# Two head-norm roots instead of one behind a recurrence, and two norm statistics moved one dense piece later, in a two-block float32 kernel

## The chip, the cores and the metric

One Trainium2 chip, one of its cores. The metric is the device time in microseconds (us) of one execution of the whole program.

## What is computed

A sequence of 512 tokens of width 1024 goes through two blocks in float32. The first block is a convolution and dilated-attention mixer, a gated feed-forward of width 2816 ("ffn") and a gated projection of a side input ("ple"). The second is a mixer with two kinds of recurrence over four heads each, and a second feed-forward. The change touches one norm in each of three places:

```python
h = rmsnorm(x, g_ffn[i])                      # ffn of block one: root over x**2
gate = causal_dwconv3(h @ w_gate[i], ...)
...
ple_gate = sigmoid(rmsnorm(x, g_ple[i]) @ w_ple_gate[i])
x = x + ple_gate * (p[i] @ w_ple_proj[i])
...
def head_rms_norm(y, g):                      # per head of 128 columns
    y = y * lax.rsqrt(jnp.mean(y * y, axis=-1, keepdims=True) + EPS)
    return y * g
y_a = sigmoid(a_o) * head_rms_norm(h_fw + h_bw, mlstm_norm)
y = concatenate([y_a, y_b], axis=-1)
return matmul(y, w_out)
```

## The kernel before

The program is written out per engine: each engine runs its own list of instructions in the order in which the code stands, and semaphores (`s_...`) tie them together. Nothing is reordered by a scheduler.

Weights come in units of 128x1024 float32 through six slots (`NS`). SyncE loads a unit into `RAW`, GpSimd splits it into a high part `WH` and the rest `WL`, and TensorE computes each float32 product as three matmuls of the high and low parts (`mm3`, lines 465 to 467). A dense column unit (`col_unit`) is eight k-tiles, 24 matmuls of 128x512. Activations are split in the same way, the high part on ScalarE and the low part on VectorE.

A norm works like this. ScalarE squares the eight tiles of x, VectorE adds them into `ACC`, TensorE multiplies `ACC` by a constant matrix (`statistic`, line 527, its sum is spread over all partitions), ScalarE takes the square root (`norm_root`, line 1219), VectorE the reciprocal `RS` (`norm_reciprocal`, line 1779). The matmuls on x itself do not wait for the root, which is only multiplied in when VectorE reads their PSUM banks. In the first feed-forward, `chunk(c)` is a gate unit (w = 0) and an up unit (w = 1) into one of `FB` = 3 pairs of banks; `statistic` stands between the two units of chunk 1. In "ple", eight output tiles of six matmuls each (`m`) are computed for the projection and copied to `PP` by ScalarE, with `statistic("ple")` behind tile m = 3; ScalarE takes the root behind its fourth copy. Then come the eight gate units, whose banks VectorE reads with `RS`.

The second mixer ends as follows. For step n = 0 to 15 (head h = n // 4, tile j = n % 4) TensorE runs `lstm_scores(n)` (lines 1063 to 1065) and `lstm_mix(n - 1)` (line 1082), VectorE `exponents(n)` (line 2281) and `weighted(n - 1)` (line 2291), and ScalarE exponentials. At some n, VectorE also finishes a head: `state_out(h)` (denominators, lines 2303 to 2317), `state_sum(h)` (line 2323, four instructions that write the head's `YM`), `state_squares(h)` (squares at 2242, their sum at 2243, and at its end the product with the opened output gate at 2333). ScalarE's `scaled_states(h)` comes between `state_out` and `state_sum`. Heads 0 and 1 are finished within the recurrence, 2 and 3 behind it. Then ScalarE takes one root over all sixteen columns of `MSS` (line 1715), VectorE its reciprocal (line 2390), and `gated(h)` (line 2267) multiplies a head by it. TensorE turns each normed head (`turn_output`, line 1115), ScalarE writes its high half `YH` (`high_turned`, line 1644) and VectorE its low half `YL` (`low_turned`, line 2349).

Those turns stand inside the output projection. TensorE goes over the k-tiles in the order

```python
order = (4, 5, 6, 7, 0, 1, 2, 3)
for q, k in enumerate(order):
    if 3 <= q < 7:
        turn_output(H2 + q - 3)
    if k >= H2: pe.wait_ge(s_y2p, k - H2 + 1)
    else:       pe.wait_ge(s_y2l, k + 1)      # low half of head k
```

with twelve matmuls for each k. Tiles 4 to 7 come from the other recurrence; their low halves are written by GpSimd (line 454) once VectorE has issued the last exponents (`s_ad`). GpSimd then waits for all four `gated` (`s_ym`) before it splits the next weight units.

Of the kernel before, what the change touches and what calls it, by code (L numbers as in the profile page):

```python
# [18 lines left out]
ACT = mybir.ActivationFunctionType  # L19
# [3 lines left out]
NT = T // P  # L23
# [8 lines left out]
H2 = 4  # L32
DV = 128
# [71 lines left out]
def build(nc, dram, out):  # L105

    ctx = ExitStack()
    with ctx:
# [26 lines left out]
        TMP = put("TMP", [P, 4, T], F32)  # L135
# [88 lines left out]
        def sem(name):  # L224
            return ctx.enter_context(nc.semaphore(name))
# [114 lines left out]
        def state(h, m):  # L340
            if h == H2 - 1:
# [18 lines left out]
        (s_sel, s_row, s_rw8, s_gabs, s_stk, s_stt, s_cols, s_dup, s_msk, s_gpr, s_lax, s_xg, s_lm) = (  # L360
            sem(f"s_{w}") for w in ("sel", "row", "rw8", "gabs", "stk", "stt", "cols", "dup", "msk", "gpr", "lax",
                                      "xg", "lm"))
        s_vb, s_aof, s_dd, s_ee, s_lv, s_gs, s_gb, s_sad, s_sao, s_go, s_oc, s_ybq = (
            sem(f"s_{w}") for w in ("vb", "aof", "dd", "ee", "lv", "gs", "gb", "sad", "sao", "go", "oc", "ybq"))
        s_apad, s_a1, s_a3, s_aqk, s_br, s_va, s_zero = (
            sem(f"s_{w}") for w in ("apad", "a1", "a3", "aqk", "br", "va", "zero"))
        s_bc, s_ms2, s_ad, s_w, s_sw, s_mo, s_hb, s_hf, s_hst, s_gn, s_y2t, s_y2h, s_y2l = (
            sem(f"s_{w}") for w in ("bc", "ms2", "ad", "w", "sw", "mo", "hb", "hf", "hst", "gn", "y2t",
                                      "y2h", "y2l"))
# [93 lines left out]
        def _(pe):  # L463
# [344 lines left out]
            def ffn(f, norm):  # L808
                S, u0 = FS[f], UNITS[f][0]

                def chunk(c, each=None, root=None):

                    for w, s in enumerate((S["pad"], S["up"])):
                        u = u0 + 2 * c + w
                        ready(u)
                        wait(pe, s, 0, 1, c - FB + 1)
                        col_unit(u, pb[2 * (c % FB) + w], AH, AL, each).then_inc(s_used, 1)
                        if root is not None and w == 0:
                            statistic(root)


                if f == "ffn2":
                    pe.wait_ge(s_mix, DK)
                    side_by_side(u0, range(4), AH, AL, (s_gh[norm], s_gl[norm]), {DK - 1: lambda: statistic(norm)})
                else:
                    ge(pe, s_x["ffn"], 4)
                    chunk(0, s_gl[norm])
                    chunk(1, None, norm)
                for c in range(2, FC):
                    chunk(c)  # L830
# [27 lines left out]
            for m in range(DK):  # L858
                u = UNITS["pproj"][0] + m // 4
                ready(u)  # L860
                if m >= 4:
                    pe.wait_ge(s_pp, m - 3)
                ins = col_tiles(u, range(2 * (m % 4), 2 * (m % 4) + 2), range(2), pb[PBANK[m % 4]], PH, PL)
                if m % 4 == 3:
                    ins.then_inc(s_used, 1)
                else:
                    ins.then_inc(s_ppj, 1)
                if m == 3:
                    statistic("ple")
            for m in range(DK):  # L870
                u = UNITS["pgate"][0] + m
# [228 lines left out]
            def turn_output(n):  # L1100

                if n < H2:
                    pe.wait_ge(s_ybr, n + 1)
                    pe.wait_ge(s_brr, H2)
                    if n == 1:
                        pe.wait_ge(s_bcc, 2 * H2)
                    if n == 3:
                        pe.wait_ge(s_yg, 1)
                else:
                    pe.wait_ge(s_ym, n - H2 + 1)  # L1110
                    pe.wait_ge(s_num, 3 * (H2 - 1))
                    pe.wait_ge(s_yg, H2)
                src = YB[:, n, :] if n < H2 else YM[:, n - H2, :]
                for i in range(NT):
                    ins = nc.tensor.transpose(pb[TBANK[n]][:, tokens(i)], src[:, tokens(i)], IDENT)
                ins.then_inc(s_y2t, 1)
# [73 lines left out]
        def _(act):  # L1190
# [455 lines left out]
            def stabilisers_copied(h):  # L1646
                act.wait_ge(s_bc, h + 1)
                if h == 0:
                    act.wait_ge(s_sad, 2 * NT)
                if h >= 2:  # L1650
                    act.wait_ge(s_ad, 2 * NT * (h - 1))
                    act.wait_ge(s_w, 2 * NT * (h - 1))
                for d in range(2):
                    A(STAB[h % 2][:, d, :], pb[d], ACT.Copy).then_inc(s_bcc, 1)

            def scaled_states(h):
# [6 lines left out]
                    ins = A(TMP[:, h % 2, tokens(i)], state(h, m)[:, 0:DV], ACT.Copy, scale=DN[:, m:m + 1])  # L1663
                ins.then_inc(s_hst, 1)

            stabilisers_copied(0)
            heads_out(1)
            for m in range(2):
# [5 lines left out]
            for n in range(NT * H2 + 1):  # L1674
                if n < NT * H2:
                    h, j = divmod(n, NT)
                    if j == 0:
                        act.wait_ge(s_bcc, 2 * h + 2)
                    if n >= 3:
                        act.wait_ge(s_mo, n - 2)  # L1680
                    for d in range(2):
                        c = CG[:, j, d, h + H2 * d:h + H2 * d + 1]
                        off = slice((j + 1) * P, T) if d == 0 else slice(0, j * P)
                        if off.stop > off.start:
                            A(WT[:, n % 3, d, off], STAB[h % 2][:, d, off], ACT.Exp, bias=c)
                    for d in range(2):
                        act.wait_ge(s_ad, 2 * n + d + 1)
                        A(WT[:, n % 3, d, tokens(j)], WT[:, n % 3, d, tokens(j)], ACT.Exp).then_inc(s_w, 1)
                    if j == 2 and h < H2 - 1:
                        stabilisers_copied(h + 1)  # L1690
                if n == NT * H2:
                    A(COL[:, 247:248], EPS_C, ACT.Sqrt)
                if n and n % NT == 0 and n < NT * H2:
                    h = n // NT - 1
                    act.wait_ge(s_mo, n)
                    if h:
                        act.wait_ge(s_hf, h)
                    for b, c in ((0, 3), (1, 3), (2, 2)):
                        A(NUM[:, 3 * b:3 * b + c, :].rearrange("p q c -> p (q c)"),
                          PS[:, 4 + b, 0:c * (DV + 1)], ACT.Copy).then_inc(s_num, 1)  # L1700
                if n % NT == 2 and n > NT:
                    scaled_states(n // NT - 1)
                if n in (5, 11):
                    m = 2 if n == 5 else 3
                    act.wait_ge(s_brr, m + 1)
                    A(TANH[m - 2][:], BR[:, m, :], ACT.Tanh, scale=0.5).then_inc(s_br, 1)
                if n == 7:
                    act.wait_ge(s_ybq, 1)
                    A(BSS[:, 0:8], BSS[:, 0:8], ACT.Sqrt, bias=EPS_C, scale=1.0 / DV)
                    A(BSS[:, 8:16], BSS[:, 8:16], ACT.Sqrt, bias=prm("eps", 4), scale=4.0 / DV).then_inc(s_gn, 1)  # L1710
                if 13 <= n < 17:
                    high_gated(range(n - 13, n - 12))
            scaled_states(H2 - 1)
            act.wait_ge(s_ybq, 2)
            A(MSS, MSS, ACT.Sqrt, bias=EPS_C, scale=1.0 / DV).then_inc(s_gn, 1)
            high_turned(range(0, H2))

            for m in range(DK):
# [21 lines left out]
        def _(dve):  # L1740
# [585 lines left out]
                dve.wait_ge(s_hf, h + 1)  # L2326

            def state_squares(h):
                ins = head_squares(YM, h, MSS, TMP[:, h % 2, :])
                if h == H2 - 1:  # L2330
                    ins.then_inc(s_ybq, 1)
                y = YM[:, h, :].rearrange("p (i c) -> p i c", i=NT)
                V_.scalar_tensor_tensor(y, AO[:, :, tokens(h)], 1.0, y, ALU.add, ALU.mult).then_inc(s_ymo, 1)

# [17 lines left out]
            for n in range(NT * H2 + 1):  # L2352
# [4 lines left out]
                if n:  # L2357
                    weighted(n - 1)
                    if n % NT == 1 and n > NT:
                        state_out(n // NT - 1)  # L2360
                    if n in (7, 11):
                        if n < 2 * NT:
                            dve.wait_ge(s_ms2, 2 * NT)
                        state_sum(n // NT - 1)
                        state_squares(n // NT - 1)
                if 1 <= n <= 2:
                    if n == 1:
                        dve.wait_ge(s_oc, 2)
# [11 lines left out]
                    V_.reciprocal(BSS, BSS).then_inc(s_bsr, 1)  # L2380
                if 12 <= n < 16:
                    yb_gated(range(n - 12, n - 11))
            state_sum(H2 - 2)
            state_out(H2 - 1)
            state_squares(H2 - 2)
            state_sum(H2 - 1)
            state_squares(H2 - 1)
            V_.memset(PAD[:, 1, 0:1], 0.0)
            dve.wait_ge(s_gn, 2)
            link(V_.reciprocal(MSS, MSS))  # L2390
            gated(0)
            for h in range(H2):
                if h + 1 < H2:
                    gated(h + 1)
                low_turned(range(h, h + 1))
            for m in range(DK - 1):
                add_square("post", m // 2, 2, m % 2)

# [172 lines left out]
```

## Time and profile before

| | before |
|---|---|
| median of 3 runs | 1296.03 us (1295.74 to 1297.51) |
| the profiled execution | 1295.97 us |
| its span (first to last instruction) | 1294.1 us |
| TensorE busy | 1275.6 us, 99% of the span |
| VectorE / ScalarE / GpSimd busy | 53% / 30% / 58% |

The span starts at the first instruction that the profiler saw; the execution's own time is 1.9 us longer. All places below are us from the span's start. In a timeline row, the number behind the start is the instruction's (or group's) duration, and the brackets say how long the engine had been idle before it and which instruction ended that. Matmuls overlap: a 128x512 one lasts 0.39 us, and the next starts 0.23 us after it.

### The profile page before, as it was taken

The numbers are of one execution on the slowest core, as the hardware profiler recorded it, in microseconds if no ns is written. First come the engines' busy times: TensorE is split into PE (matmuls) and PEld (weight loads), VectorE is DVE, ScalarE is ACT, GpSimd is POOL, SyncE is SP. The second block draws the span as 40 slices with busy tenths as digits, with TensorE's granted clock in tenths as the row PEclk, the third lists the DMA queues.
The fourth block names the chain that finished last, engine by engine and source line by source line (L and its number), as shares of the span: only waits on it lengthen the run. The fifth ranks groups of instructions, "written<-read, shape, count | busy, mean of one in ns | idle before, by whom it ended". The sixth has DMA issues, their size and how long they took to land.

```text
span 1294.1 us, 16113 instructions
## 1 busy us (share of the span) xinstructions
PE 1275.6 (99%) x6432; PEld 1042.4 (81%) x6432; DVE 683.8 (53%) x923; ACT 394.2 (30%) x716; POOL 756.2 (58%) x448
## 2 busy tenths in 40 slices
PE   8999999999999999999999999999899999999998
PEld 6888877788888888888888888778788888888886
DVE  5453563887444432123467878684678644447003
ACT  4332474322111111003346365573332211110002
POOL 6855533676666646668665445224649766666660
PEclk9999999999999999999999999999899999999999
DMA  7222211323233323334333122102133223323331
GB/s 287 82 70 78 82 50 50 114 83 97 98 98 98 98 79 107 93 97 132 96 100 99 50 82 82 34 18 82 49 130 94 95 94 96 98 95 98 98 98 65
DMA packets 34207, 117.85 MB, mean 91 GB/s; under 512 B 3812, under 2 KB 4324, under 8 KB 34004
## 3 DMA queue, kind: packets, MB, share of 16 engines
q1 hardware_dynamic: 32976, 114.66, 28.1%
q10 hardware_dynamic: 1156, 2.16, 0.5%
q8 instruction: 51, 0.84, 0.3%
q14 instruction: 24, 0.20, 0.1%
HBM read 114.71 MB, written 2.10 MB: 90 GB/s over the span
## 4 chain that ended last, share of the span: by engine, by line
PE 95%; DVE 3%; ACT 1%; DMA 1%; issue 1%; POOL 0%; SPq 0%; DVEq 0%; ACTq 0%
PE PS L465 28%; PE PS L467 28%; PE PS L466 28%; PE PS L1082 1%; PE PS L967 1%; DVE ACC L1762 1%; PE PS L691 1%; PE PS L668 1%; PE PS L499 1%; PE PS L558 1%; PE PS L500 1%; PE PS L502 1%; PE PS L679 1%; PE PS L950 1%; DMA RAW<-in_w 1%
## 5 line engine op out<-in xcount | busy, mean ns | idle before, releaser
L422 POOL TENSOR_TENSOR WL<-RAW,WH 128x1024 fp32r<-128x1024 f32 (+1 forms) x216 | 509.3, 2358 | 18.0
L419 POOL TENSOR_SCALAR WH<-RAW 128x1024 fp32r<-128x1024 f32 (+1 forms) x216 | 234.4, 1085 | 446.5 <-DMA RAW<-in_w 402.3
L465 PE MATMUL PS<-AH,WH 128*128 128x512 f32 x896 | 351.2, 392 | 2.3 <-POOL WL L422 1.3
L467 PE MATMUL PS<-AH,WL 128*128 128x512 f32 x896 | 348.9, 389 | 0.0
L466 PE MATMUL PS<-AL,WH 128*128 128x512 f32 x896 | 348.7, 389 | 0.0
L465 PEld LDWEIGHTS PS<-AH,WH 128*128 128x128 f32 x896 | 168.2, 188 | 40.6 <-POOL WL L422 2.1
L467 PEld LDWEIGHTS PS<-AH,WL 128*128 128x128 f32 x896 | 168.2, 188 | 35.2
L466 PEld LDWEIGHTS PS<-AL,WH 128*128 128x128 f32 x896 | 168.2, 188 | 34.7 <-issue 0.2
L1407 ACT ACTIVATE TMP<-PAD,PRM 128x512 f32<-128x512 f32 x44 | 35.9, 817 | 125.9 <-DVE PAD L2015 125.9
L1412 ACT ACTIVATE SH<-TMP 128x512 fp32r<-128x512 f32 x44 | 27.8, 632 | 136.9 <-DVE TMP L2030 136.9
L465 PE MATMUL PS<-SH,WH 128*128 128x512 f32 x176 | 68.5, 389 | 0.0
L466 PE MATMUL PS<-SL,WH 128*128 128x512 f32 x176 | 68.5, 389 | 0.0
L467 PE MATMUL PS<-SH,WL 128*128 128x512 f32 x176 | 68.5, 389 | 0.0
L465 PE MATMUL PS<-WH,SH 128*128 128x512 f32 x176 | 68.5, 389 | 0.0
L466 PE MATMUL PS<-WL,SH 128*128 128x512 f32 x176 | 68.5, 389 | 0.0
L467 PE MATMUL PS<-WH,SL 128*128 128x512 f32 x176 | 68.5, 389 | 0.0
L2030 DVE TENSOR_TENSOR TMP<-TMP 128x512 f32<-128x512 f32 x44 | 62.7, 1426 | 7.3 <-ACT TMP L1410 2.8
L2010 DVE TENSOR_TENSOR TMP<-PS,RS 128x512 f32<-128x512 f32 x44 | 30.2, 687 | 67.9 <-PE PS L467 67.9
L2021 DVE SCALAR_TENSOR_TENSOR TMP<-PAD,PRM,TMP 128x512 f32<-128x512 f32 x44 | 44.7, 1015 | 36.6 <-ACT TMP L1407 36.6
L2015 DVE TENSOR_TENSOR PAD<-PS,RS 128x512 f32<-128x512 f32 x44 | 30.3, 688 | 53.1 <-PE PS L467 53.0
L1410 ACT ACTIVATE TMP<-TMP 128x512 f32<-128x512 f32 x44 | 27.8, 633 | 90.3 <-DVE TMP L2024 90.3
L1762 DVE TENSOR_TENSOR ACC<-ACC,SQ 128x512 f32<-128x512 f32 x41 | 47.2, 1150 | 14.0 <-ACT SQ L1208 12.4
(365 smaller groups left out, 2033.0 us busy)
## 6 DMA issues: line engine op xcount, KB each, us to landing
RAW<-in_w SPq DMA_DIRECT2D x185, 512.0 KB, 3.5
RAW<-in_w SPq DMA_DIRECT2D x16, 384.0 KB, 3.0
RAW<-in_w SPq DMA_DIRECT2D x16, 320.0 KB, 2.9
X<-in_x SPq DMA_DIRECT2D x4, 512.0 KB, 6.9
BT<-in_bias SPq DMA_DIRECT2D x1, 2048.0 KB, 9.4
out<-FX SPq DMA_DIRECT2D x4, 256.0 KB, 2.1
out<-FX ACTq DMA_DIRECT2D x4, 256.0 KB, 2.0
PIN<-in_p ACTq DMA_DIRECT2D x1, 512.0 KB, 3.4
```

The source lines that it names most:

```text
L419: nc.gpsimd.tensor_scalar(WH[:, slot, 0:width], RAW[:, slot, 0:width], 1.0, 1.0, ALU.mult, ALU.mult).then_inc(s_hi, 1)
L422: nc.gpsimd.tensor_tensor(WL[:, slot, 0:width], RAW[:, slot, 0:width], WH[:, slot, 0:width].bitcast(F32), ALU.subtract).then_inc(s_split, 1)
L465: nc.tensor.matmul(o, lh, rh, start=start, stop=False)
L466: nc.tensor.matmul(o, lh, rl, start=False, stop=False)
L467: return nc.tensor.matmul(o, ll, rh, start=False, stop=stop)
L1407: A(TMP[:, j, :], PAD[:, j, 0:T], ACT.Identity, bias=prm_at("fcb" + sfx, 0, i, 2, j), scale=prm_at("fcw" + sfx, 0, i, 2, j)).then_inc(S["t ...
L1410: A(TMP[:, j, :], TMP[:, j, :], func).then_inc(S["act"].sem, 1)
L1762: V_.tensor_tensor(ACC[:], ACC[:], SQ[:, j % 2, :], ALU.add).then_inc(s_acc[n].sem, 1)
L2010: V_.tensor_tensor(TMP[:, 2 + j, :], pb[2 * ((2 * i + j) % FB) + 1], RS[:], ALU.mult).then_inc(S["up"].sem, 1)
L2015: V_.tensor_tensor(PAD[:, j, o:o + T], pb[2 * ((2 * i + j) % FB)], RS[:], ALU.mult).then_inc(S["pad"].sem, 1)
L2021: V_.scalar_tensor_tensor(t, PAD[:, j, 1:T + 1], prm_at("fcw" + sfx, FC, i, 2, j), t, ALU.mult, ALU.add).then_inc(S["ta"].sem, 1)
L2030: V_.tensor_tensor(TMP[:, 2 + j, :], TMP[:, j, :], TMP[:, 2 + j, :], ALU.mult).then_inc(S["h"].sem, 1)
```

## The change

Two statistics stand one dense piece later. In the first feed-forward the sum is taken behind both units of chunk 1, in "ple" behind tile m = 5. In the second mixer the root is taken in two parts: the four columns of head 0, then the twelve of the others, and the squares of head 1 leave the recurrence. The turns of the normed heads get one wait more (`s_hf`, all four heads summed), since head 0 is now normed while PSUM is still being read.

```diff
-                        if root is not None and w == 0:
+                        if root is not None and w == (norm == "ffn"):
                             statistic(root)
...
-                if m == 3:
+                if m == 5:
                     statistic("ple")
...
                     pe.wait_ge(s_ym, n - H2 + 1)
+                    pe.wait_ge(s_hf, H2)
...
+            def mixed_roots(part):
+                act.wait_ge(s_mq, part + 1)
+                m = MSS[:, ROOTS[part]]
+                A(m, m, ACT.Sqrt, bias=EPS_C, scale=1.0 / DV).then_inc(s_gn, 1)
...
                 if n == NT * H2:
                     A(COL[:, 247:248], EPS_C, ACT.Sqrt)
+                    mixed_roots(0)
...
             scaled_states(H2 - 1)
-            act.wait_ge(s_ybq, 2)
-            A(MSS, MSS, ACT.Sqrt, bias=EPS_C, scale=1.0 / DV).then_inc(s_gn, 1)
+            mixed_roots(1)
             high_turned(range(0, H2))
...
             def state_squares(h):
-                ins = head_squares(YM, h, MSS, TMP[:, h % 2, :])
-                if h == H2 - 1:
-                    ins.then_inc(s_ybq, 1)
+                ins = head_squares(YM, h, MSS, TMP[:, int(h == H2 - 1), :])
+                if h in (0, 2):
+                    ins.then_inc(s_mq, 1)
+
+            def state_opened(h):
                 y = YM[:, h, :].rearrange("p (i c) -> p i c", i=NT)
...
                         state_sum(n // NT - 1)
-                        state_squares(n // NT - 1)
+                        if n < 2 * NT:
+                            state_squares(0)
+                            state_opened(0)
...
             state_sum(H2 - 2)
             state_out(H2 - 1)
-            state_squares(H2 - 2)
+            V_.memset(PAD[:, 1, 0:1], 0.0)
+            inverse_roots(0)
+            gated(0)
+            state_squares(1)
             state_sum(H2 - 1)
             state_squares(H2 - 1)
-            V_.memset(PAD[:, 1, 0:1], 0.0)
-            dve.wait_ge(s_gn, 2)
-            link(V_.reciprocal(MSS, MSS))
-            gated(0)
-            for h in range(H2):
-                if h + 1 < H2:
-                    gated(h + 1)
-                low_turned(range(h, h + 1))
+            state_squares(H2 - 2)
+            state_opened(1)
+            inverse_roots(1)
+            gated(1)
+            state_opened(H2 - 2)
+            gated(2)
+            low_turned(range(0, 1))
+            state_opened(H2 - 1)
+            gated(3)
+            low_turned(range(1, H2))
```

VectorE in the recurrence, at step n = 11, before. `YM` is the head's output, `WT` the weights of a step, `TANH` and `BR` the gate of the other recurrence.

```order
L2323 SCALAR_TENSOR_TENSOR YM<-NUM,COL,TMP 128x128 x4
L2242 TENSOR_TENSOR TMP<-YM 128x512
L2243 TENSOR_REDUCE COL<-TMP 128x4
L2333 SCALAR_TENSOR_TENSOR YM<-AO,YM 128x512
L2281 SCALAR_TENSOR_TENSOR WT<-STB,COL,NEG 128x128 x2
L2291 SCALAR_TENSOR_TENSOR WT<-PS,WT 128x128
L2291 SCALAR_TENSOR_TENSOR WT<-PS,WT 128x512
```

And the same place in the changed kernel, whose lines are numbered seven higher here.

```order
L2330 SCALAR_TENSOR_TENSOR YM<-NUM,COL,TMP 128x128 x4
L2288 SCALAR_TENSOR_TENSOR WT<-STB,COL,NEG 128x128 x2
L2298 SCALAR_TENSOR_TENSOR WT<-PS,WT 128x128
L2298 SCALAR_TENSOR_TENSOR WT<-PS,WT 128x512
L2346 SCALAR_TENSOR_TENSOR BR<-TANH_108,BR 128x512
```

Three instructions of head 1 no longer stand ahead of the exponents of step 12.

VectorE behind the recurrence, before, from the denominators' reciprocal of head 3 on. `COL` holds the sums and roots, `YL<-PS` is the low half of a turned head.

```order
L2317 RECIPROCAL COL<-COL 128x8
L2242 TENSOR_TENSOR TMP<-YM 128x512
L2243 TENSOR_REDUCE COL<-TMP 128x4
L2333 SCALAR_TENSOR_TENSOR YM<-AO,YM 128x512
L2323 SCALAR_TENSOR_TENSOR YM<-PS,COL,TMP 128x128 x4
L2242 TENSOR_TENSOR TMP<-YM 128x512
L2243 TENSOR_REDUCE COL<-TMP 128x4
L2333 SCALAR_TENSOR_TENSOR YM<-AO,YM 128x512
L2388 MEMSET PAD 128x1
L2390 RECIPROCAL COL<-COL 128x16
L2267 SCALAR_TENSOR_TENSOR YM<-YM,COL 128x512 x2
L2349 SCALAR_TENSOR_TENSOR YL<-PS,PRM,YH 128x512
```

The same place in the changed kernel, first from that reciprocal to the squares behind the last sum.

```order
L2324 RECIPROCAL COL<-COL 128x8
L2401 MEMSET PAD 128x1
L2397 RECIPROCAL COL<-COL 128x4
L2274 SCALAR_TENSOR_TENSOR YM<-YM,COL 128x512
L2249 TENSOR_TENSOR TMP<-YM 128x512
L2250 TENSOR_REDUCE COL<-TMP 128x4
L2330 SCALAR_TENSOR_TENSOR YM<-PS,COL,TMP 128x128 x4
L2249 TENSOR_TENSOR TMP<-YM 128x512
L2250 TENSOR_REDUCE COL<-TMP 128x4
L2249 TENSOR_TENSOR TMP<-YM 128x512
L2250 TENSOR_REDUCE COL<-TMP 128x4
L2342 SCALAR_TENSOR_TENSOR YM<-AO,YM 128x512
```

And from there to the first low half.

```order
L2397 RECIPROCAL COL<-COL 128x12
L2274 SCALAR_TENSOR_TENSOR YM<-YM,COL 128x512
L2342 SCALAR_TENSOR_TENSOR YM<-AO,YM 128x512
L2274 SCALAR_TENSOR_TENSOR YM<-YM,COL 128x512
L2358 SCALAR_TENSOR_TENSOR YL<-PS,PRM,YH 128x512
```

The first normed head now stands ahead of the last sum, and the first low half behind three normed heads instead of two, with two more pairs of squares between.

TensorE in chunk 1 of the first feed-forward, before, with waits: the statistic stands where one weight unit ends and the next begins (`s_split`).

```order
L466 MATMUL PS<-AL,WH 128x512
L467 MATMUL PS<-AH,WL 128x512
L527 MATMUL PS<-ACC,CST 128x512 [waits s_acc]
L465 MATMUL PS<-AH,WH 128x512 [waits s_split]
L466 MATMUL PS<-AL,WH 128x512
```

In the changed kernel the same end of a unit, and 24 matmuls later the statistic.

```order
L467 MATMUL PS<-AL,WH 128x512
L468 MATMUL PS<-AH,WL 128x512
L466 MATMUL PS<-AH,WH 128x512 [waits s_split]
L467 MATMUL PS<-AL,WH 128x512
...
L468 MATMUL PS<-AH,WL 128x512
L528 MATMUL PS<-ACC,CST 128x512 [waits s_acc]
L466 MATMUL PS<-AH,WH 128x512 [waits s_split]
```

The statistic moved behind the up unit of chunk 1.

## Rows read from the trace of the kernel before

**Rows 1.** The page: its head, and busy time and share of each engine.
```profile
span 1294.1 us, 16113 instructions
PE 1275.6 (99%) x6432; PEld 1042.4 (81%) x6432; DVE 683.8 (53%) x923; ACT 394.2 (30%) x716; POOL 756.2 (58%) x448
```

**Rows 2.** TensorE's waits: us in total, times, longest.
```profile
PE PS L499 <- ACT AH L1206: 3.0, 1, 3.0
...
PE PS L1082 <- DVE WT L2291: 0.2, 1, 0.2
```

**Rows 3.** Timeline of TensorE, statistic of the first feed-forward: start, us, instruction [idle].
```profile
255.15 0.39 PE L467 MATMUL PS<-AH,WL 128*128 128x512 f32 x1
256.10 1.13 PE L527 MATMUL PS<-ACC,CST 128*128 128x512 f32 x2 [0.57 <-DVE ACC L1762]
...
257.30 0.40 PE L466 MATMUL PS<-AL,WH 128*128 128x512 f32 x1
```

**Rows 4.** Timeline around the statistic of "ple": TensorE, then VectorE.
```profile
605.03 0.40 PE L467 MATMUL PS<-PH,WL 128*128 128x512 f32 x1
...
606.35 0.39 PE L466 MATMUL PS<-PL,WH 128*128 128x512 f32 x1
...
602.16 2.89 DVE L1762 TENSOR_TENSOR ACC<-ACC,SQ 128x512 f32<-128x512 f32 x1
608.09 3.35 DVE L1779 RECIPROCAL RS<-RS 128x512 f32<-128x512 f32 x1 [3.04 <-ACT RS L1219]
617.34 0.69 DVE L2069 TENSOR_TENSOR TMP<-PS,RS 128x512 f32<-128x512 f32 x1 [5.90 <-PE PS L467]
```

**Rows 5.** Timeline of VectorE behind the first feed-forward's statistic.
```profile
257.99 3.35 DVE L1779 RECIPROCAL RS<-RS 128x512 f32<-128x512 f32 x1 [1.94 <-ACT RS L1219]
261.38 0.69 DVE L2015 TENSOR_TENSOR PAD<-PS,RS 128x512 f32<-128x512 f32 x1
```

**Rows 6.** Timeline of TensorE, steps 11 and 12, then 13 and 14, of the recurrence.
```profile
859.94 0.39 PE L1065 MATMUL PS<-AQL,KQH 64*128 64x512 f32 x1
...
862.71 0.50 PE L1063 MATMUL PS<-KQH 64*128 64x512 f32 x1
...
866.02 0.39 PE L1065 MATMUL PS<-AQL,KQH 64*128 64x512 f32 x1
...
868.09 0.49 PE L1063 MATMUL PS<-KQH 64*128 64x512 f32 x1
```

**Rows 7.** Timeline of GpSimd: the four low halves of the other recurrence.
```profile
867.64 5.11 POOL L454 TENSOR_TENSOR YL<-BR,YH 128x512 fp32r<-128x512 f32 x4 [15.49 <-DVE WT L2281]
```

**Rows 8.** Timeline of VectorE from the sum of head 2 to the first low half.
```profile
869.89 3.26 DVE L2323 SCALAR_TENSOR_TENSOR YM<-NUM,COL,TMP 128x128 f32<-128x128 f32 x4
...
875.97 1.12 DVE L2323 SCALAR_TENSOR_TENSOR YM<-PS,COL,TMP 128x128 f32<-128x128 f32 x4
877.12 0.69 DVE L2242 TENSOR_TENSOR TMP<-YM 128x512 f32<-128x512 f32 x1
...
878.45 0.68 DVE L2333 SCALAR_TENSOR_TENSOR YM<-AO,YM 128x512 f32<-128x512 f32 x1
879.06 0.25 DVE L2390 RECIPROCAL COL<-COL 128x16 f32<-128x16 f32 x1
...
881.51 0.75 DVE L2349 SCALAR_TENSOR_TENSOR YL<-PS,PRM,YH 128x512 fp32r<-128x512 f32 x1 [0.87 <-ACT YH L1644]
```

**Rows 9.** Timeline of TensorE: the turns of heads 0 and 1, the first product of k-tile 0.
```profile
879.29 0.39 PE L467 MATMUL PS<-YH,WL 128*128 128x512 f32 x1
880.09 0.66 PE L1115 MATMUL PS<-CST,YM 128*128 128x128 f32 x4 [0.42 <-DVE YM L2267]
...
883.36 0.60 PE L1115 MATMUL PS<-CST,YM 128*128 128x128 f32 x4
883.72 0.48 PE L465 MATMUL PS<-YH,WH 128*128 128x512 f32 x1
```

**Rows 10.** Windows: length, busy of PE, PEld, DVE, ACT, POOL; granted clock, DMA share, GB/s.
```profile
920.00:960.00 40.00, 36.02 (x145) 29.24 (x146) 32.47 (x40) 14.56 (x23) 12.40 (x7) 0.87 0.22 84
```

More of the change, by code:

```diff
@@ L362, in build @@
                                       "xg", "lm"))
-        s_vb, s_aof, s_dd, s_ee, s_lv, s_gs, s_gb, s_sad, s_sao, s_go, s_oc, s_ybq = (
-            sem(f"s_{w}") for w in ("vb", "aof", "dd", "ee", "lv", "gs", "gb", "sad", "sao", "go", "oc", "ybq"))
+        s_vb, s_aof, s_dd, s_ee, s_lv, s_gs, s_gb, s_sad, s_sao, s_go, s_oc, s_ybq, s_mq = (
+            sem(f"s_{w}") for w in ("vb", "aof", "dd", "ee", "lv", "gs", "gb", "sad", "sao", "go", "oc", "ybq", "mq"))
         s_apad, s_a1, s_a3, s_aqk, s_br, s_va, s_zero = (
             sem(f"s_{w}") for w in ("apad", "a1", "a3", "aqk", "br", "va", "zero"))
+        ROOTS = (slice(0, NT), slice(NT, NT * H2))
         s_bc, s_ms2, s_ad, s_w, s_sw, s_mo, s_hb, s_hf, s_hst, s_gn, s_y2t, s_y2h, s_y2l = (
@@ L2382, in _, with inverse_roots @@
                     yb_gated(range(n - 12, n - 11))
+            def inverse_roots(part):
+                dve.wait_ge(s_gn, 2 + part)
+                r = MSS[:, ROOTS[part]]
+                link(V_.reciprocal(r, r))
             state_sum(H2 - 2)
             state_out(H2 - 1)
-            state_squares(H2 - 2)
+            V_.memset(PAD[:, 1, 0:1], 0.0)
+            inverse_roots(0)
+            gated(0)
+            state_squares(1)
             state_sum(H2 - 1)
             state_squares(H2 - 1)
-            V_.memset(PAD[:, 1, 0:1], 0.0)
-            dve.wait_ge(s_gn, 2)
-            link(V_.reciprocal(MSS, MSS))
-            gated(0)
-            for h in range(H2):
-                if h + 1 < H2:
-                    gated(h + 1)
-                low_turned(range(h, h + 1))
+            state_squares(H2 - 2)
[8 more added lines that the diff above has]
+            low_turned(range(1, H2))
             for m in range(DK - 1):
```

## The prediction

> **What bounds the kernel now.** The page comes first: TensorE is busy for 1275.6 of 1294.1 us [rows 1], so only 18.5 us are not its own, and an edit on another engine is worth what it takes out of TensorE's gaps. So I read TensorE's waits next: they are few, and the longest, 3.0 us, lies behind the change, at the root of the mixer's output [rows 2]. Three gaps touch what is edited. For each I opened TensorE's timeline and counted from start to start, since a wait also costs a restart that the wait table leaves out.
>
> First feed-forward: the last matmul ahead of the statistic starts at 255.15, the second one behind it at 257.30, 2.15 us [rows 3]. Around the "ple" statistic the same four steps take 606.35 - 605.03 = 1.32 us, with no wait in the row [rows 4]. The gap is worth 2.15 - 1.32 = 0.83 us.
>
> Recurrence: from the third score matmul to the next step's first one, 859.94 to 862.71, 2.77 us; two steps on, the same instructions (ten mixing matmuls and a turn) take 868.09 - 866.02 = 2.07 us [rows 6]. The gap is worth 0.70 us, though the wait table shows 0.2 [rows 2]: the second half of the mixing waited too. What it waits for is `weighted(11)` on VectorE, and ahead of that stand the squares and the product of head 1.
>
> Output projection: the turn of head 0 starts 0.80 us behind the matmul before it, where 0.23 is the pace; 0.57 us, waiting for `gated(0)` [rows 9]. The projection's first k-tiles hide the rest of VectorE's tail.
>
> All gaps together: 0.83 + 0.70 + 0.57 = 2.1 us, 0.16% of the time. That is the most that the three edits can take out of these places.
>
> **The change part by part.**
>
> *Statistic of the first feed-forward.* It moves behind 24 matmuls, 24 x 0.23 = 5.5 us. `ACC` is complete at about 256.05, just before the statistic starts [rows 3], so the 0.83 us go. The root comes later by 5.5 - 0.8 = 4.7 us: reciprocal from 257.99 to 262.7 on, end near 266.0, first bank read at 266.1 instead of 261.38 [rows 5]. Who waits? The gate unit of chunk 3 needs the pair of banks of chunk 0. It starts after two more units, 11 us behind the statistic: about 260.8 + 0.9 + 10.9 = 272.6. VectorE is done by 266.8, 5.8 us earlier. Later chunks have the same distance or more, as TensorE takes 10.9 us for a chunk. I cost this at zero; the cover would have to shrink by 5.8 us. Gain 0.83.
>
> *Statistic of "ple".* `ACC` is complete at 602.16 + 2.89 = 605.05, and the statistic's place comes at 605.03 + 0.23 = 605.26 [rows 4]. No wait, so nothing to gain. The move is over twelve matmuls, 2.7 us. The reciprocal now ends at 611.44 and would end at 614.2; it is first used at 617.34 when a gate unit is finished [rows 4]. 3.2 us of cover are left. On ScalarE the copies of tiles 4 to 7 are queued behind the root, and the second gate unit waits for them; TensorE needs them only after a further unit of 5.5 us. On TensorE tiles 6 and 7 wait only for copies 3 and 4, which stand ahead of the root. Zero.
>
> *Head 1's squares and product leave the recurrence.* Three instructions, from 877.12 to 879.06 on the same forms, 1.94 us [rows 8]. `weighted(11)` comes up to 1.94 us earlier than before, and the gap of 0.70 us closes. What is late next is TensorE itself: in steps 13 and 14 it runs at its pace of 2.07 us [rows 6]. So TensorE reaches the projection 0.70 us sooner: the place of the first turn is 879.29 - 0.70 + 0.23 = 878.82 [rows 9], the second turn 883.36 - 880.09 - 0.07 (the restart) = 3.20 us on, at 882.02, and the first product of k-tile 0 0.36 us behind that, at 882.38.
>
> *The tail on VectorE.* Here the new order must be added up. Start to start, from rows 8: a pair of squares 878.45 - 877.12 = 1.33; a product of 128x512 0.61; a state sum 877.12 - 875.97 = 1.15; reciprocal 0.25, and 0.28 with its link; a low half 0.75. `state_out(3)` is what is left between the end of head 2's sum, 873.15, and 875.97: 2.82 - 1.33 - 0.61 = 0.88.
>
> Call t0 the end of head 2's sum. From there: denominators 0.88, first reciprocal 0.28, `gated(0)` 0.61, squares of head 1 1.33, sum of head 3 1.15, which makes t0 + 4.25. Then two pairs of squares 2.66, product 0.61, reciprocal 0.28, `gated(1)` 0.61, making t0 + 8.41. Then product and `gated(2)` 1.22, and the first low half 0.75: t0 + 10.38. Before, that low half ended at 882.26, t0 + 9.11.
>
> t0 is the uncertain one. Four sums of this kind take 1.15 us for head 3, but 3.26 us for head 2 [rows 8], and the latter end 0.40 us behind GpSimd's four low halves, 867.64 + 5.11 = 872.75 [rows 7]: VectorE gets in only between GpSimd's instructions. The Trainium skill, page "SBUF — State Buffer", section "Who interferes with whom", says that a VectorE instruction with two SBUF inputs and a GpSimd instruction that reads SBUF exclude each other for a whole instruction. By that rule head 2's sums (both inputs in SBUF) are blocked and head 3's (one input in PSUM) are not, and the trace agrees: 3.26 against 1.12 us. So t0 hangs on the end of GpSimd's work, which starts when VectorE issues its last exponents. With TensorE 0.7 us ahead these come some 0.5 to 0.9 us earlier; but the fourth low half waits for a high half which ScalarE writes behind its new first root, so it gains less. I take 0.45 us: t0 = 872.7. Bounds: 873.15 (nothing earlier), and 871.0, if VectorE is not held at all (the mixing of head 3 must be finished by then, which is TensorE's place).
>
> Now the waits, with t0 = 872.7. The turn of head 0 needs `gated(0)` (t0 + 1.77 = 874.5) and, newly, all four sums (t0 + 4.25 = 876.95); TensorE comes at 878.82. No wait: 0.57 us gained. The turn of head 1 needs t0 + 8.41 = 881.1; TensorE comes at 882.02. No wait. k-tile 0 needs the low half at t0 + 10.38 = 883.1; TensorE comes at 882.38 and is stopped until about 883.15. The next low halves have twelve matmuls and a turn of time each, as before. Against 883.72 before [rows 9] that is 0.57 us gained over the whole mixer, out of 0.70 + 0.64. With t0 = 873.15 it is 0.1 us, with t0 below 871.9 the full 1.34.
>
> ScalarE has one root more, ahead of a high half that is not needed for 8 us. GpSimd's next splits wait for `gated(3)`, which stands behind one low half instead of two, and TensorE needs them only after the dense k-tiles: zero. SyncE's queue is passed by nothing.
>
> **Sum.** 0.83 + 0.57 = 1.40 us off the profiled execution of 1295.97, whose distance to the median 1296.03 is 0.06: 1294.6. With the bounds of t0: 1295.0 and 1293.8. What a measurement of this kernel can tell from no change is about 0.2%, 2.6 us, so this would count as the same.
>
> **Rivals.**
>
> *GpSimd lets VectorE through.* The fourth low half may come so late that a gap opens for two or three sums. Then t0 is 871.9 or less, no new wait at k-tile 0, and the gain is 0.83 + 1.34 = 2.2 us: 1293.8. For it: each sum is short, 1.15 / 4 = 0.29 us. Against it: in the rows the four low halves run without a gap [rows 7].
>
> *The tail gives it all back.* The chain to the first low half is 10.38 instead of 9.11 us and has several waits of VectorE on itself. If it ends at 884.5 instead of 883.1, the mixer loses the 0.83 us that the feed-forward wins: 1296.0, no change. For it: my sum takes steps that overlap, at their shortest. Against it: 1.4 us over ten steps is a lot.
>
> *A new stop slows the clock (the slower side).* Behind TensorE's gaps at the mixer's root the granted clock is 0.87 on average over 40 us [rows 10]; between its two levels 2.4 and 1.2 GHz that is 40 x 0.13 / 0.5 = 10.4 us at the lower one. If the new stop at k-tile 0 did the same in the dense projection, it would cost half of 10.4 us: 5.2, and the time would be 1294.6 + 5.2 = 1299.8, 0.3% slower. It decides from a stop as long as the 3.0 us of rows 2, not from the 0.57 us of rows 9, behind which twelve matmuls and a turn take 3.27 us, full pace. My stop is 0.8 us. The Trainium skill's page "TensorE: Matmul & The Clock Gate", section "What's actually happening", ties the clock to how busy the array has been of late; the trace agrees, and by it a stop of this length in dense work would not lower it.
>
> *The clock behind the root recovers sooner.* The 10.4 us include 3.0 us of idle; the rest costs up to 3.7 us, and no row ties its end to an instruction. If half to all of it went, the time would be 1292.7 to 1290.9. It may as well go the other way by a microsecond.
>
> **How the numbers follow.** Forecast 0.40; let through 0.20; given back 0.21; clock lost 0.07; clock won 0.12. Range: 1292.9 to 1297.0 takes in the first three with a microsecond for the clock on either side, and leaves out 0.19. Faster by over 0.2% (below 1293.4): the clock won and 0.06 of the second case, 0.18. Slower by over 0.2%: 0.07. The same: 0.75.
>
> **What would show it.** Statistic of the first feed-forward: no idle ahead of it, and 1.32 us over the four steps; if it waits still, `ACC` is not what held it. Chunk 3: no wait. "ple": no change on TensorE, ScalarE's last copy behind the root. Recurrence: 2.07 us in steps 11 and 12; if more, ScalarE's exponentials bound it too. Projection: no idle ahead of the first turn, and an idle of 0.3 to 1.0 us ahead of the first matmul of k-tile 0, ended by the low half on VectorE. Head 2's sum still over 2 us. What would make it wrong: a clock dip at another place, or a wait in a unit that I called covered.

## The result and the profile after

| | before | after |
|---|---|---|
| median | 1295.74 us (11 runs, 1294.93 to 1298.17) | 1292.90 us (11 runs, 1291.64 to 1296.29) |
| ratio after / before | | 0.9976, interval 0.9967 to 0.9985 |
| the profiled execution, its span | 1295.97, 1294.1 us | 1292.15, 1290.3 us |

The change makes the kernel 0.24% faster: 2.8 us by the medians, 3.1 us by the ratio, 1.9 to 4.3 us by its interval. The forecast was 1294.6 us, to be counted as the same; the gain is about twice the 1.40 us of the sum.

The page after, its head and busy times:

```profile
span 1290.3 us, 16120 instructions
PE 1273.3 (99%) x6432; PEld 1041.1 (81%) x6432; DVE 690.6 (54%) x924; ACT 394.1 (31%) x717; POOL 756.7 (59%) x448
```

TensorE's work is the same, 6432 instructions; 17.0 us of the span are now not its own, 18.5 before [rows 1]. Its waits after (us in total, times, longest):

```profile
PE PS L500 <- ACT AH L1208: 2.6, 1, 2.6
PE PS L627 <- DVE PAD L1795: 2.0, 1, 2.0
PE PS L554 <- DVE RS L1781: 1.7, 1, 1.7
```

None of the waits at the edited places is left in that table: no statistic (L528), no mixing (L1083), no turn (L1117). What is left at the root of the mixer's output is 2.6 us against 3.0 [rows 2].

To find where time went I took the start of every TensorE instruction in both traces and followed the difference. It changes at a few places only. TensorE at the feed-forward's statistic, after:

```profile
260.50 0.39 PE L468 MATMUL PS<-AH,WL 128*128 128x512 f32 x1
260.73 1.02 PE L528 MATMUL PS<-ACC,CST 128*128 128x512 f32 x2
...
261.81 0.39 PE L467 MATMUL PS<-AL,WH 128*128 128x512 f32 x1
```

The four steps take 1.31 us, without idle time, against 2.15 [rows 3]. The recurrence, step 11 to 12, and the turns of heads 0 and 1, after:

```profile
859.02 0.39 PE L1066 MATMUL PS<-AQL,KQH 64*128 64x512 f32 x1
...
861.10 0.49 PE L1064 MATMUL PS<-KQH 64*128 64x512 f32 x1
...
877.55 0.39 PE L468 MATMUL PS<-YH,WL 128*128 128x512 f32 x1
877.79 0.60 PE L1117 MATMUL PS<-CST,YM 128*128 128x128 f32 x4
...
881.00 0.60 PE L1117 MATMUL PS<-CST,YM 128*128 128x128 f32 x4
881.35 0.48 PE L466 MATMUL PS<-YH,WH 128*128 128x512 f32 x1
```

2.08 us instead of 2.77 [rows 6]; the turn 0.24 us behind the matmul ahead of it instead of 0.80 [rows 9]; and no stop ahead of k-tile 0, where 0.3 to 1.0 us had been forecast. VectorE after, from the sum of head 2 to the first low half, and GpSimd's four low halves:

```profile
868.18 2.15 DVE L2330 SCALAR_TENSOR_TENSOR YM<-NUM,COL,TMP 128x128 f32<-128x128 f32 x4
...
873.41 1.12 DVE L2330 SCALAR_TENSOR_TENSOR YM<-PS,COL,TMP 128x128 f32<-128x128 f32 x4
...
880.00 0.74 DVE L2358 SCALAR_TENSOR_TENSOR YL<-PS,PRM,YH 128x512 fp32r<-128x512 f32 x1
```

```profile
865.85 3.80 POOL L455 TENSOR_TENSOR YL<-BR,YH 128x512 fp32r<-128x512 f32 x3 [14.62 <-DVE WT L2288]
870.01 1.46 POOL L455 TENSOR_TENSOR YL<-BR,YH 128x512 fp32r<-128x512 f32 x1 [0.36 <-ACT YH L1641]
```

The low half ends at 880.74, 0.61 us ahead of TensorE's 881.35. The length of the tail was right: head 2's sum ends at 868.18 + 2.15 = 870.33, and from there it is 10.41 us, forecast 10.38. What was wrong is where it begins. TensorE is 0.92 us ahead of the kernel before at this point (859.94 - 859.02, step 11), so on that kernel's time scale the sum ends at 871.25, where 872.7 had been forecast. It took 2.15 us, not 3.26 [rows 8], and the reason that the trace suggests is that GpSimd's fourth low half came 0.36 us after the third, waiting for the high half that ScalarE writes behind its table load and its new first root.

The differences, profile against profile: start of the program 0.1; statistic of the feed-forward 0.82; "ple" 0; recurrence 0.79, of which 0.1 lies behind step 12; first turn 0.65 with its restart; root of the mixer's output 1.4, where nothing was edited. So 2.3 us at the edited places, and more than half as much again at a place that the change doesn't touch. The experiments ask three things: is the gap on GpSimd the reason that there is no stop; is each edit worth what its place shows; and does the root's 1.4 us belong to the change.

### The profile page after: what moved, and what is told of

It is laid out like the page before. It is cut to its first block, busy times and chain, and to the rows that moved or that the text cites. A ratio compares the mean times of both kernels' runs of the same rounds, so it can differ in the third digit from the quotient of the medians.

```text
span 1290.3 us, 16120 instructions
## 1 busy us (share of the span) xinstructions
PE 1273.3 (99%) x6432; PEld 1041.1 (81%) x6432; DVE 690.6 (54%) x924; ACT 394.1 (31%) x717; POOL 756.7 (59%) x448
## 4 chain that ended last, share of the span: by engine, by line
PE 97%; DVE 1%; DMA 1%; ACT 1%; issue 0%; POOL 0%; SPq 0%; DVEq 0%; ACTq 0%
PE PS L466 29%; PE PS L468 28%; PE PS L467 28%; PE PS L1083 2%; PE PS L968 1%; PE PS L692 1%; PE PS L669 1%; PE PS L500 1%; PE PS L559 1%; PE PS L501 1%; PE PS L680 1%; PE PS L503 1%; PE PS L951 1%; DMA RAW<-in_w 1%; PE PS L1064 0%; PE PS L942 0%
```

## The experiments

Each ratio below is taken against the kernel before, timed beside it: median 1296.24 us for the first four kernels, 1295.97 us for the next four. Each median is of eleven executions, of nine for the kernel without the gap and of six for the changed kernel with added matmuls. An interval of a ratio is about 1.2 us wide on either side, so the times rarely tell these edits apart, and the traces carry the argument.

**One statistic alone.** The kernel before with the first line of the diff:

```diff
-                        if root is not None and w == 0:
+                        if root is not None and w == (norm == "ffn"):
```

> Kernel before, with the first feed-forward's statistic alone one unit later. My theory (the planned edits gave 2.2 us, the rest of the 2.8 us is the clock at the mixer's root): no idle ahead of the statistic, TensorE 0.8 us sooner from there to the end, so 0.8 us less at the same granted clock. Rival (the edits act on each other, or the root's clock depends on the shift): 1.5 us or more.

Measured: 1295.07 us, ratio 0.9988 (0.9979 to 0.9997). In the trace TensorE wins 0.8 us at this place and nothing elsewhere. Chunk 3 waits for nothing: the root's move by one weight unit is covered, as costed.

**The other statistic alone.** `m == 3` becomes `m == 5`.

> Kernel before, with the statistic of ple alone two output tiles later. My theory: nothing on TensorE changes, 0.0 us. Rival: the root's copies queued behind it on ScalarE delay a gate unit, 0.3 us or more slower.

Measured: 1295.27 us, 0.9991 (0.9982 to 1.0). In this profile, against the one of before, TensorE's starts are the same to 0.2 us until the root. By these two profiles the edit is worth nothing; the last experiment shows why that reading was too narrow.

**The mixer alone.** The changed kernel with both statistics put back.

> The changed kernel with both statistics put back: the mixer's part alone. My theory: 0.75 us in the recurrence and 0.65 at the first turn, 1.4 us together, no stop at k-tile 0, head 2's sum near 2.15 us. Rival (the mixer's part won only because the feed-forward's shift changed the meeting with GpSimd): a stop at k-tile 0 of 0.4 us or more, 0.6 to 1.0 us together.

Measured: 1294.86 us, 0.9989 (0.998 to 0.9998). 0.80 us are won in the recurrence and 0.64 at the first turn, 1.44 together: the whole of the two gaps (0.70 + 0.64), and 0.1 in a later step of the recurrence. By their times the three edits alone add up to 1.6 + 1.2 + 1.4 = 4.2 us, against 3.1 for all of them at once; with these intervals that is no contradiction and no proof. GpSimd, and VectorE's sum of head 2:

```profile
868.23 3.79 POOL L455 TENSOR_TENSOR YL<-BR,YH 128x512 fp32r<-128x512 f32 x3 [14.63 <-DVE WT L2288]
872.39 1.46 POOL L455 TENSOR_TENSOR YL<-BR,YH 128x512 fp32r<-128x512 f32 x1 [0.37 <-ACT YH L1641]
```

```profile
870.56 2.14 DVE L2330 SCALAR_TENSOR_TENSOR YM<-NUM,COL,TMP 128x128 f32<-128x128 f32 x4
```

The gap is there without the statistics too, so it comes from the mixer's own edit.

**The changed kernel without the gap.** ScalarE writes the fourth high half ahead of its table load and the first root, so that GpSimd's four low halves follow on one another again.

```diff
                 if n == NT * H2:
+                    high_gated(range(H2 - 1, H2))
                     A(COL[:, 247:248], EPS_C, ACT.Sqrt)
                     mixed_roots(0)
...
-                if 13 <= n < 17:
+                if 13 <= n < 16:
```

> The changed kernel with ScalarE's last high half of the other recurrence ahead of its table load and first root, so that GpSimd's four low halves run without a gap. Theory of the gap: head 2's sum takes 2.9 to 3.3 us instead of 2.15, the first low half ends about 1 us later against TensorE, and TensorE stops 0.3 to 0.5 us at k-tile 0: 0.4 us slower than the changed kernel. Rival (the sum was short for another reason, the later end of GpSimd does not matter): sum stays near 2.15 us, no stop, same time.

GpSimd, then VectorE, then TensorE at the second turn and k-tile 0:

```profile
867.89 5.09 POOL L455 TENSOR_TENSOR YL<-BR,YH 128x512 fp32r<-128x512 f32 x4 [14.64 <-DVE WT L2289]
```

```profile
870.21 3.18 DVE L2331 SCALAR_TENSOR_TENSOR YM<-NUM,COL,TMP 128x128 f32<-128x128 f32 x4
...
883.06 0.74 DVE L2359 SCALAR_TENSOR_TENSOR YL<-PS,PRM,YH 128x512 fp32r<-128x512 f32 x1
```

```profile
883.07 0.60 PE L1117 MATMUL PS<-CST,YM 128*128 128x128 f32 x4
883.86 0.50 PE L466 MATMUL PS<-YH,WH 128*128 128x512 f32 x1 [0.19 <-DVE YL L2359]
```

The sum takes 3.18 us again, the low half ends at 883.80, which is 10.41 us behind the sum's end, and the forecast stop appears: 0.79 us between turn and product instead of 0.35, 0.44 us lost, where the sum had 0.77. With the gap gone, the forecast's picture is what happens, and the smaller stop goes with an earlier GpSimd: TensorE is 1.12 us behind the kernel before here (861.06 at step 11), so on that kernel's time scale GpSimd is done at 871.86, 0.9 us earlier than before [rows 7], where 0.45 had been taken. The time, 1293.78 us, 0.9977 (0.9967 to 0.9986), can't show 0.4 us; the trace does.

**The gap in the kernel before.** GpSimd's fourth low half waits until VectorE has summed head 2.

```diff
                 pool.wait_ge(s_y2h, m + 1)
+                if m == H2 - 1:
+                    pool.wait_ge(s_hf, H2 - 1)
```

> Kernel before, GpSimd's fourth low half waits until head 2 is summed; TensorE needs it 8 us later. If GpSimd's instructions hold VectorE's: head 2's sum takes about 2.0 us instead of 3.26, all behind it comes 1 us sooner, and the idle of 0.42 us ahead of the first turn is gone: 0.6 us faster at the same clock. Rival (VectorE is slow there for its own reasons, such as waits on ScalarE): the sum stays above 3 us and the idle stays.

VectorE and GpSimd:

```profile
871.53 2.23 DVE L2325 SCALAR_TENSOR_TENSOR YM<-NUM,COL,TMP 128x128 f32<-128x128 f32 x4
...
874.70 1.04 DVE L2244 TENSOR_TENSOR TMP<-YM 128x512 f32<-128x512 f32 x1
```

```profile
869.29 3.80 POOL L456 TENSOR_TENSOR YL<-BR,YH 128x512 fp32r<-128x512 f32 x3 [15.56 <-DVE WT L2283]
873.90 1.28 POOL L456 TENSOR_TENSOR YL<-BR,YH 128x512 fp32r<-128x512 f32 x1 [0.82 <-DVE YM L2325]
```

The sum is 1.0 us shorter than in [rows 8], the squares behind it now pay 0.35 us for the moved low half, and TensorE's idle time at the first turn is gone (0.6 us). So 0.6 us of the mixer's 1.44 can be had by one wait on GpSimd, with no split root. Time 1295.18 us, 0.9991 (0.9982 to 0.9999).

**The squares alone.** The kernel before with head 1's squares and product behind the recurrence, and one root as before. (The buffer of the squares and one link between two instructions change with it.)

```diff
-                        state_squares(n // NT - 1)
+                        if n < 2 * NT:
+                            state_squares(0)
...
             state_out(H2 - 1)
+            state_squares(1)
             state_squares(H2 - 2)
```

> Kernel before, head 1's squares and product moved behind the recurrence, but one root over all heads as before. My theory: recurrence 0.7 us sooner, but the first turn now waits for three heads' squares: idle 1.5 to 2.5 us instead of 0.4, so 0.5 to 1.3 us slower than before. Rival (the earlier start alone carries it, the split root is not needed): idle under 1 us and no slower than before.

TensorE's wait at the first turn, from the table of waits:

```profile
PE PS L1115 <- DVE YM L2267: 2.4, 1, 2.4
```

Slower, 1298.46 us, 1.0016 (1.0007 to 1.0024). In the trace 0.8 us are won in the recurrence and 2.0 lost at the turn, a net loss of 1.2 us, which was expected; the time shows 2.1 us, with an interval of 0.9 to 3.1. The split root is what pays for the move. One more thing from this trace, GpSimd and then VectorE:

```profile
868.80 3.79 POOL L454 TENSOR_TENSOR YL<-BR,YH 128x512 fp32r<-128x512 f32 x3 [14.68 <-DVE WT L2281]
872.78 1.39 POOL L454 TENSOR_TENSOR YL<-BR,YH 128x512 fp32r<-128x512 f32 x1 [0.18 <-ACT YH L1639]
```

```profile
871.13 3.19 DVE L2323 SCALAR_TENSOR_TENSOR YM<-NUM,COL,TMP 128x128 f32<-128x128 f32 x4
```

GpSimd's gap is 0.18 us, and head 2's sum takes 3.19 us, as long as with no gap; 0.36 us let VectorE in. There is no new root in this kernel, so half of the 0.36 us comes with the move of the squares, which brings GpSimd's start forward by 0.18 us more than the high half that its fourth instruction needs; the other half comes with the new root.

**The root's clock held up.** Both kernels with five matmuls of a constant (128x384) more at the root, whose results nothing reads:

```diff
             root_columns("post")
+            filler(2)
             root_broadcast("post")
+            filler(3)
```

> The changed kernel with five matmuls that nobody reads (128x384 float32, into a free bank) put into TensorE's two idles at the mixer's root, two ahead of the broadcast and three behind it. Clock theory (the spread of the runs and about 0.5 us of the result is the clock that falls there): the granted clock stays at 1.0 around the root, the first product of the second feed-forward follows at full speed, 2.5 to 4 us faster than the changed kernel, and the runs lie closer together. Rival (the fill only delays the broadcast and the first product): 0.5 us or more slower.

> Kernel before with the same five matmuls at the root. With the clock out of the way, its distance to the filled changed kernel is the edits' own worth. My theory: 2.2 to 2.4 us. Rival (the change helps the root itself): 2.8 us or more.

The changed kernel takes 1293.25 us (0.9972, 0.996 to 0.9985), the kernel before 1295.19 (0.999, 0.9982 to 0.9999). The window of the root in the first (length, busy of PE, PEld, DVE, ACT, POOL, clock, DMA share, GB/s), and a row of its waits:

```profile
918.00:932.00 14.00, 11.91 (x53) 8.44 (x53) 11.74 (x16) 5.27 (x11) 8.59 (x5) 1.00 0.11 38
```

```profile
PE PS L503 <- DVE AL L1766: 1.3, 1, 1.3
```

The clock stays at its full level, 2.4 GHz, and TensorE then waits 1.3 us for VectorE's low halves: the full clock here is worth far less than the 10.4 us of [rows 10] suggest. So the expectation of the first kernel, 2.5 to 4 us faster, missed: its median is no better than that of the changed kernel, and in the traces TensorE is 0.9 us (changed) and 1.6 us (before) quicker across the root than in the first profile of the same kernel without the added matmuls. Its six executions do lie closer together, 2.6 us apart against 4.7, but the eleven of the filled kernel before do not, 3.2 against 3.2. One kernel by the other is 0.9972 / 0.9990 = 0.9982, 2.3 us with some 2 us of doubt either way, so by itself it does not confirm the edits' 2.3 us; their two traces do, with 0.8 + 0 + 0.8 + 0.6 us at the edited places. The root isn't wholly out of the comparison, though: the filled changed kernel is 0.6 us quicker across it.

**The same two kernels, profiled again.** In the profiles up to here (those with added matmuls apart) the low clock at the root lasts 10.2 us in the kernel before and three of its variants, and 6.8 us in the changed kernel, two of its variants and the squares alone. That looks like a property of the new mixer.

> The changed kernel profiled once more. In the profiles so far the low clock at the mixer's root lasts about 6.7 us in the four kernels with the new mixer or part of it (the changed kernel, the mixer alone, the one without the gap, the squares alone) and about 10.2 us in the four with the old one; in the former the broadcast takes 1.16 us and the first product starts 3.8 us behind the broadcast's start, in the latter 1.8 to 2.1 and 4.8 us. Theory A, the stretch belongs to the kernel: again 6.7 us and 3.8 us, and the root's 1.4 us are part of what the change gains. Theory B, it is drawn anew in each execution: the two kinds appear in both kernels.

> The kernel before, profiled once more. Theory A: again 10.2 us at the low clock, 4.8 us from the broadcast to the first product. Theory B: 6.7 us and 3.8 us may as well come.

The third profile of each, with the same expectations, came with them. The executions took 1293.36 and 1294.16 us (changed), 1296.22 and 1296.33 us (before). The windows in which the clock fell and rose, first the changed kernel's first profile, then its third:

```profile
920.00:920.50 0.50, 0.00 (x0) 0.00 (x0) 0.50 (x1) 0.00 (x0) 0.50 (x1) 0.86 0.00 0
927.00:927.50 0.50, 0.50 (x4) 0.42 (x3) 0.50 (x2) 0.00 (x0) 0.00 (x0) 0.81 0.00 0
```

```profile
919.00:919.50 0.50, 0.00 (x0) 0.00 (x0) 0.50 (x2) 0.33 (x2) 0.43 (x1) 0.62 0.33 131
929.00:929.50 0.50, 0.50 (x3) 0.36 (x3) 0.50 (x2) 0.50 (x2) 0.00 (x0) 0.64 0.00 0
```

And the kernel before, first and third profile:

```profile
921.00:921.50 0.50, 0.50 (x4) 0.50 (x5) 0.11 (x1) 0.00 (x0) 0.50 (x1) 0.82 0.00 0
931.50:932.00 0.50, 0.50 (x4) 0.41 (x3) 0.47 (x2) 0.00 (x0) 0.00 (x0) 0.94 0.00 0
```

```profile
924.50:925.00 0.50, 0.00 (x0) 0.00 (x0) 0.47 (x2) 0.00 (x0) 0.50 (x1) 0.71 0.00 0
931.50:932.00 0.50, 0.50 (x4) 0.42 (x3) 0.50 (x2) 0.42 (x1) 0.00 (x0) 0.96 0.00 0
```

A mean of 0.86 over half a microsecond, between levels 1 and 0.5, puts the fall 0.36 us into it. So: the changed kernel 6.8 and 10.2 us, the kernel before 10.2 and 6.8 us (the other profile of each: 6.8 and 10.2). Both lengths come in both kernels: the stretch is drawn anew in each execution, and the root's 1.4 us can't be put down to the edit. Where the clock falls decides what it costs. In the changed kernel's first profile it falls behind the broadcast, whose matmuls take 1.16 us, and the first product starts 3.8 us behind their start; in the third it has fallen before, and they take 2.07 and 4.8 us:

```profile
918.70 1.16 PE L554 MATMUL PS<-RS,CST 128*128 128x128 f32 x8 [1.74 <-DVE RS L1781]
```

```profile
919.56 2.07 PE L554 MATMUL PS<-RS,CST 128*128 128x128 f32 x8 [1.47 <-DVE RS L1781]
```

These profiles showed a second thing, for which they were not made. The "ple" statistic in the second profile of the kernel before, TensorE and VectorE:

```profile
604.97 0.39 PE L467 MATMUL PS<-PH,WL 128*128 128x512 f32 x1
605.85 1.13 PE L527 MATMUL PS<-ACC,CST 128*128 128x512 f32 x2 [0.49 <-DVE ACC L1762]
...
607.05 0.40 PE L466 MATMUL PS<-PL,WH 128*128 128x512 f32 x1
```

```profile
601.44 2.91 DVE L1752 SCALAR_TENSOR_TENSOR AL<-X,PRM,AH 128x512 fp32r<-128x512 f32 x1 [0.80 <-ACT AH L1206]
604.27 1.52 DVE L1762 TENSOR_TENSOR ACC<-ACC,SQ 128x512 f32<-128x512 f32 x1
```

```profile
601.41 2.39 POOL L422 TENSOR_TENSOR WL<-RAW,WH 128x1024 fp32r<-128x1024 f32 x1
```

It waits: 2.08 us over the four steps instead of 1.32 [rows 4]. GpSimd's split began 0.03 us ahead of VectorE's low half, which was held for all of it, and the sum behind it ended at 604.27 + 1.52 = 605.79 instead of 605.05. In the first profile that low half took 0.75 us, and the sum was the one that was held [rows 4]. That the order of the two engines decides it is read from the traces; no experiment changed it. They agree, though: in the three profiles in which the low half takes 2.9 us the two instructions start within 0.03 us of each other, in the four without a wait VectorE leads by 0.06 to 0.31 us, and in the eighth it is an earlier instruction of GpSimd that holds the low half, to 1.18 us. Over the eight profiles with the statistic at its old place the four steps take 1.32 us in four, and 1.71, 2.08, 2.11 and 2.12 in the others, 0.34 us above 1.32 on average; in all six with the new place, 1.31. So the edit of "ple" removes a wait that came in four of eight executions.

The third profile of the kernel before and the second of the changed one drew alike: low clock at the program's start, 6.8 us of it at the root. They took 1296.33 and 1293.36 us, 2.97 apart. TensorE's starts give: 0.84 for the feed-forward, 0.39 for "ple", 0.79 for the recurrence, 0.63 for the turn, 2.65 together, and 0.2 given back at the root; the start of the program has most of the rest, 0.4.

## Why the prediction was wrong, step by step

**Feed-forward statistic, 0.83 us: right.** 0.82 after, 0.8 alone.

**"ple", zero: wrong.** "No wait, so nothing to gain" was read from one execution, in which the slack was 605.26 - 605.05 = 0.2 us. The duration in that very row, 2.89 us for an addition, was a sign that VectorE was being held there, as the sums in [rows 8] were. Worth about 0.3 us on average, 0 to 0.8 in one execution.

**Recurrence, 0.70 us: right.** 2.08 us over the step, where 2.07 was forecast; with the 0.1 us of a later step it is 0.79 after, 0.80 in the mixer alone.

**First turn, 0.57 us: right.** 0.56 from start to start, and 0.65 with the restart, which the sum counted too.

**The tail's length, t0 + 10.38: right.** 10.41 us. It did not give it all back.

**t0 = 872.7, and with it "is stopped until about 883.15": wrong.** This is the step that failed in the sum: it tied the end of head 2's sum to the end of GpSimd's four low halves. GpSimd's own end was forecast well: 870.01 + 1.46 + 0.92 = 872.39 on the time scale of the kernel before, 0.36 us earlier than in [rows 7], where 0.45 was taken. But the sum no longer ended behind it: at 871.25, it ended 1.1 us ahead, and below the 871.9 from which the prediction itself reckons no stop. The text had the fact that decides (the fourth low half waits for a high half behind the new root) and used it to make GpSimd's end later, but not to ask who gets in meanwhile. It was its own rival, "GpSimd lets VectorE through", with the right price of 2.2 us and a chance of 0.20. The trace with the gap closed shows the forecast's stop; the gap alone in the kernel before shortens the sum by 1.0 us. Here the Trainium skill's page "SBUF — State Buffer", section "Who interferes with whom", says that the shared ports are an exclusive lock and that the order of issue decides who is blocked; the trace agrees (3.18 us with nothing but GpSimd's next instruction behind the last, 2.15 with a gap of 0.36).

**"A new stop slows the clock": did not happen.** There was no stop. In the variant with one, the pace behind it is full.

**"The clock behind the root recovers sooner": a draw, not an effect.** The profile after shows it, with 1.4 us, but so does one of three profiles of the kernel before, and one of three of the changed kernel lacks it. Whether the change shifts the odds stays open: with the old end of the mixer one of six profiles has the short stretch, with the new one four of five, which is too few to tell, and five of the six short ones are executions whose clock was low at the program's start, against one of the six long ones: the two draws may hang together.

By the runs the sum reads 0.8 + 0.3 + 0.8 + 0.65 = 2.6 us, which lies in the measured 1.9 to 4.3. Of the 1.4 to 1.7 us by which the forecast fell short, 0.8 is t0, 0.3 "ple", 0.1 the later step of the recurrence, and 0.2 to 0.5 is not accounted for: it is within the interval of the measurement.

## What to carry to other kernels

Where two engines exclude each other, the duration of an instruction says who was held: an addition of 2.9 us next to one of 1.5 or 0.7 marks a slack that can't be trusted from one execution. When an edit delays an engine that others are held by, ask what slips into the gap, before asking when that engine ends. And a stretch that the edit doesn't touch, but that differs between two profiles, wants a second profile of each before it is put on the account.

## What the runs showed of the hardware

The low clock at the root lasts 10.2 or 6.8 us, in twelve profiles without filling matmuls, and nothing between. It fell between 0.5 and 3.5 us after TensorE had gone idle: in the changed kernel 3.4 us in the first profile (idle from 918.70 - 1.74 = 916.96) and 1.0 in the third (idle from 918.09). The two lengths differ in this: the six short stretches began 2.9 to 3.5 us after that moment, the six long ones 0.5 to 2.0. The Trainium skill's page "TensorE: Matmul & The Clock Gate", section "What's actually happening", says that what the gate watches doesn't start anew with the kernel; the trace agrees, in that the same instructions meet the fall at different places. The start of the program has such a draw too: in eight of the fourteen profiles the matmuls between about 13 and 18 us run at the lower level for 3.4 us, in the others at the full one. At 200 us from the start the eight are 1.0 to 2.0 us behind the first profile of the kernel before; one of the others is 0.8 behind as well, so the clock is not all of it. The executions of one kernel lie 3 to 5 us apart, more than the change is worth; the draws at the start, at "ple" and at the root are of that size together, but no run shows that they are all of it.

Of two instructions that GpSimd issues back to back, VectorE is held by both: four sums, which take 1.12 us where one input is in PSUM, took 3.2 us beside low halves that follow on one another or stand 0.18 us apart, and 2.15 beside a gap of 0.36.
